# The second phase from attention on in two groups of chunks, with expert rows fetched meanwhile

### What is the reference?

```python
def chunk(x):                                   # x: 128 tokens x 1024
    q = (x @ w_q).reshape(PEER_CHUNK, PEER_HEADS, 2, PK_HALF)
    s = jnp.einsum('chpd,hpnd->chpn', q, sub_keys)
    st, it = lax.top_k(s, 16)                   # per half-head
    cand = (st[:, :, 0, :, None] + st[:, :, 1, None, :]).reshape(PEER_CHUNK, PEER_HEADS, -1)
    best, pos = lax.top_k(cand, 16)
    eidx = ...                                  # 8 heads x 16 = 128 experts for each token
    g = jax.nn.softmax(best, axis=-1)
    act = jax.nn.gelu(einsum('chkd,cd->chk', u_tab[eidx], x))
    return einsum('chk,chkd->cd', g * act, v_tab[eidx])
```

### Which lines change?

From attention on, phase 1 runs in two groups: latent chunk 1 alone, then chunks 2 to 4. Each group has its own gate, output, projection and expert-query stages and loads their weight tiles (20 of 1 MB) anew. The first group ends with the top 16 of chunk 1's half-heads; VectorE routes its eight heads inside the second group's attention. The five-slot stretch takes 128 u and 96 v rows of the context chunk and 64 u rows of chunk 1. The ring starts with chunk 1's other 64 u rows (in six slots, three for each half-head of the second group's `pq`), then 32 v rows of the context chunk, which TensorE adds up. Chunk 2's top 16 and sums of scores are taken in that `pq` stage.

```diff
+    groups = {0: ((0, NT[0]),), 1: ((0, 1), (1, NT[1]))}
+        for g, (t0, t1) in enumerate(groups[ph]):
+            output_tiles("ga", "ao", g)
+            for n in range(D // TC):
+                tile((ph, "out", n, g), (ph, "mix", n, t1 - 1))
+            for i in range(0, HP, 2):
+                tile((ph, "pq", i, g), (ph, "pq", i + 1, g))
...
+    FRONT_V, FRONT_U = 96, 64
+    FRONT_ROWS = SLOTS + FRONT_V + FRONT_U
-    EARLY_SLOTS, EARLY = 6, 36
-    EARLY_ROWS = 2
+    EARLY_SLOTS, EARLY = 6, SLOTS - FRONT_U
+    EARLY_ROWS = 3
+    first_turns = [("u", C1, k) for k in range(FRONT_U, SLOTS)] + [("v", 0, k) for k in range(FRONT_V, SLOTS)]
...
                 # VectorE, attention
-                    serve(4)
+                        if (ph, g) == (1, 1):
+                            for h in range(PH * i // len(qs), PH * (i + 1) // len(qs)):
+                                best_sums(C1, h)
+                                experts(C1, h, h + 1)
+                                ids(C1, h, h + 1)
+                                heads1[0] += 1
+                        else:
+                            serve(6)
...
-                serve(16)
-                merge("ga", "ao", KD)
+                    serve(12 if g else 4)
+                    merge("ga", "ao", KD * (1 + g), g, c0, c1, 8 if g else 2)
+                    if (ph, g) == (1, 1):
+                        routed(C1)
...
                 # VectorE, expert queries and scores
+                        elif g == 0:
+                            topk(C1, hp, full((ph, "sc", hp, g))[:, 0:P])
+                            free((ph, "sc", hp, g))
+                            serve(1)
                         else:
-                            dve.wait_ge(score_ready, hp + 1)
-                            topk(0, hp, scores_now[hp % 2])
+                            if hp % 2:
+                                dve.wait_ge(score_ready, hp + 1)
+                                route(C1 + 1, hp // 2)
+                            rows(EARLY_ROWS)
...
                 # VectorE, first step of the ring
+                    pieces = range(PH if step is steps[0] else 0, PIECES)
+                    for n, piece in enumerate(pieces):
                         route(step[0][1] + 1, piece)
-                        rows(left * (piece + 1) // PIECES - left * piece // PIECES)
+                        rows(left * (n + 1) // len(pieces) - left * n // len(pieces))
```

More of the change, by code:

```diff
@@ L81, in hybrid_step, with quads, first_quad @@
     AHEAD = 4
-    def quads(ph):
-        return [(n, kv) for kv in range(NKV) for n in range(NT[ph])]
+    groups = {0: ((0, NT[0]),), 1: ((0, 1), (1, NT[1]))}
+    def quads(ph, g):
+        return [(n, kv) for kv in range(NKV) for n in range(*groups[ph][g])]
+    def first_quad(ph, g):
+        return NKV * (CH0[ph] + groups[ph][g][0])
     unit(("vcols",), 0)
@@ L152, in hybrid_step @@
[L152 to L175, removed]
+        ada_after = {3 * i + 3: n for i, n in enumerate(ada_topk)}
+        for g, (t0, t1) in enumerate(groups[ph]):
+            qs = quads(ph, g)
+            for h in range(G):
+                unit((ph, "s", qs[0], h), h)
+            for i, q in enumerate(qs):
+                if i + 1 < len(qs):
+                    for h in range(G):
+                        unit((ph, "s", qs[i + 1], h), h)
+                unit((ph, "o", q), 6)
+                if i == len(qs) - 1:
+                    unit((ph, "ga", 0, g), 0)
+                for h in range(G):
+                    unit((ph, "pt", q, h), 4 + h % 2)
+                if i:
+                    unit((ph, "ot", qs[i - 1]), 7)
+            unit((ph, "ga", 1, g), 1)
+            unit((ph, "ot", qs[-1]), 7)
+            for m in range(2, AHEAD):
+                unit((ph, "ga", m, g), m)
+            output_units("ga", "ao", g)
+            def h2_units(t):
+                for i in range(2):
+                    unit((ph, "h2", t, i), 4 + 2 * (t % 2) + i)
+            for t in range(t0, t1):
+                for n in range(D // TC):
+                    unit((ph, "mix", n, t), n)
+                if t > t0:
+                    h2_units(t - 1)
+            h2_units(t1 - 1)
+            if ph == 0:
+                norm1_units(1)
+            sc_banks = 4 if (ph, g) == (1, 0) else 2
+            for hp in range(HP):
+                unit((ph, "pq", hp, g), 4 + hp % 2)
+                if hp:
+                    unit((ph, "sc", hp - 1, g), (hp - 1) % sc_banks)
+                    if ph == 0 and hp in ada_after:
+                        unit(("ada", ada_after[hp]), 2)
+            unit((ph, "sc", HP - 1, g), (HP - 1) % sc_banks)
@@ L212, in hybrid_step @@
             tile((ph, "q", h), (ph, "q", h + 1))
[L213 to L220, removed]
+        for g, (t0, t1) in enumerate(groups[ph]):
+            output_tiles("ga", "ao", g)
+            for n in range(D // TC):
+                tile((ph, "out", n, g), (ph, "mix", n, t1 - 1))
+            for i in range(0, HP, 2):
+                tile((ph, "pq", i, g), (ph, "pq", i + 1, g))
+                for hp in (i, i + 1):
+                    if ph == 0 and hp in ada_after:
+                        tile(("ada", ada_after[hp]), ("ada", ada_after[hp]))
     slot = {key: i % WR for i, key in enumerate(tiles)}
@@ L247, in hybrid_step @@
     DIAGS = 4
-    SOFT_AT = 96
+    SOFT_LAG = 22
+    FRONT_V, FRONT_U = 96, 64
+    FRONT_ROWS = SLOTS + FRONT_V + FRONT_U
     PIECES = PH + 4
-    EARLY_SLOTS, EARLY = 6, 36
-    EARLY_ROWS = 2
-    turns = [(*step[n % len(step)], n // len(step)) for step in steps for n in range(len(step) * SLOTS)]
+    EARLY_SLOTS, EARLY = 6, SLOTS - FRONT_U
+    EARLY_ROWS = 3
+    first_turns = [("u", C1, k) for k in range(FRONT_U, SLOTS)] + [("v", 0, k) for k in range(FRONT_V, SLOTS)]
+    step_turns = [first_turns] + [[(*step[n % len(step)], n // len(step)) for n in range(len(step) * SLOTS)]
+                                  for step in steps[1:]]
+    turns = [turn for part in step_turns for turn in part]
+    diffs_at, begin = {}, 0
+    for step, part in zip(steps, step_turns):
+        if step[0][0] == "u" and step[0][1] + 1 < NCH:
+            diffs_at[step[0][1] + 1] = begin + len(part) * PH // PIECES if begin else -SOFT_LAG
+        begin += len(part)
+    u_end = {c: n for n, (table, c, k) in enumerate(turns) if table == "u" and k == SLOTS - 1}
     taken = {"vector": 0, "tensor": 0}
@@ L272, in hybrid_step @@
     last_by_tensor = {c: k for (table, c, k), b in zip(turns, by) if b == "tensor"}
+    first_by_tensor = {c: SLOTS - len([1 for (_, c_, _), b in zip(turns, by) if b == "tensor" and c_ == c])
+                       if c == 0 else 0 for c in last_by_tensor}
     RING0 = 5
@@ L339, in hybrid_step @@
         ktok = sb("ktok", [P, KVW])
+        side = attn[:, at_cos:at_cos + 2 * N1]
+        side_v = side[:, 0:HP * TOPK].rearrange("p (h k) -> p h k", h=HP)
+        side_i = side[:, HP * TOPK:2 * HP * TOPK].bitcast(U32).rearrange("p (h k) -> p h k", h=HP)
+        side_hot = side[:, 2 * HP * TOPK:2 * HP * TOPK + TOPK * TOPK]
+        side_cand = ktok[:, 0:TOPK * TOPK]
         keysT = sb("keysT", [P, HP, NKEY])
@@ L435, in var2 @@
             return NT[0] + t if ph == 0 else 2 * NT[0] + NT[1] + t
-        o_units = [(ph, "o", q) for ph in PHASES for q in quads(ph)]
-        ot_units = [(ph, "ot", q) for ph in PHASES for q in quads(ph)]
+        o_units = [(ph, "o", q) for ph in PHASES for g in range(len(groups[ph])) for q in quads(ph, g)]
+        ot_units = [(ph, "ot", q) for ph, _, q in o_units]
         def values_done(eng, Q, h):
@@ L724, in score_units @@
                         close_unit(key, last)
[L726 to L772, removed]
@@ L804, in _ @@
-                turn_h2(NT[ph] - 1)
-                if ph == 0:
-                    norm1(1)
-                end_stage()
-                def scores(hp):
-                    pe.wait_ge(pq_ready, HP * ph + hp + 1)
-                    u = open_unit((ph, "sc", hp))
-                    for t in range(NT[ph]):
-                        last = nc.tensor.matmul(u[:, t * P:(t + 1) * P], pq_sb[hp % 2][:, t * P:(t + 1) * P],
-                                                keysT[:, hp, :], start=True, stop=True)
-                    close_unit((ph, "sc", hp), last)
@@ L817, in _ @@
-                for hp in range(HP):
-                    w = arrived((ph, "pq", hp - hp % 2))
-                    feature_unit((ph, "pq", hp), w, (hp % 2) * P, featT)
-                    if hp:
-                        scores(hp - 1)
-                        if ph == 0 and hp in ada_after:
-                            adaln(ada_after[hp])
-                scores(HP - 1)
-                if ph:
-                    pe.drain().then_inc(tiles_left, 1)
-                if ph == 0:
-                    pe.wait_ge(state_ready, 2 * LB)
-                    u = open_unit(("state",))
```

(168 more changed lines are left out.)

467 lines of the change are left out of this document (221 added, 246 removed).

### Where does the old version spend its time?

One profiled execution on the slowest core, in us unless ns is written; L12 is line 12 of the kernel. 1 busy time (PEld: TensorE's weight loads), 2 busy tenths in 40 slices (PEclk: granted clock), 3 DMA queues, 4 the chain that ended last, 5 costly groups with the idle time before them and its releaser, 6 DMA issues.

```text
span 2674.5 us, 19693 instructions
## 1 busy us (share of the span) xinstructions
PE 1912.5 (72%) x5863; PEld 938.1 (35%) x5863; DVE 1726.9 (65%) x3577; ACT 466.8 (17%) x1065; POOL 1412.1 (53%) x1284
## 2 busy tenths in 40 slices
PE   6779667989977897795001777667776677777776
PEld 2568543444336545552000222222222222222222
DVE  1331386977689778488999676657666554444555
ACT  0451202552004200111000111111111111111211
POOL 0000001325634556032877777777777877777775
PEclk9899788999988898898555999999999999999999
DMA  8657454658965798263987999999999999999998
GB/s 287 199 190 232 161 177 157 212 183 294 355 229 197 250 371 292 93 207 124 314 308 267 358 393 374 370 367 392 393 396 369 334 398 407 409 409 409 409 410 322
DMA packets 310372, 803.72 MB, mean 301 GB/s; under 512 B 23230, under 2 KB 142830, under 8 KB 310260
## 3 DMA queue, kind: packets, MB, share of 16 engines
q0 software_dynamic: 184320, 671.17, 67.1%
q1 hardware_dynamic: 125948, 131.31, 15.1%
HBM read 799.44 MB, written 2.94 MB: 300 GB/s over the span
## 4 chain that ended last, share of the span: by engine, by line
DVE 25%; POOL 22%; PE 21%; DMA 15%; issue 12%; ACT 3%; DVEq 1%; SPq 0%; ACTq 0%; PEldq 0%; POOLq 0%; PEld 0%
POOL big L1611 14%; PE bank L625 11%; DMA big<-in_peer_v_dram,eidx 7%; PE bank L843 5%; POOL attn L1611 4%; POOL ring_more L1611 3%; DVE big L1209 3%; ACT work L866 2%; DMA attn<-in_peer_v_dram,eidx 2%; PE bank L609 2%; DMA ring_more<-in_peer_u_dram,eidx 2%; DMA ring_more<-in_peer_v_dram,eidx 2%; DVE attn L1209 2%; PE bank L799 1%; DVE ring_more L1209 1%
## 5 line engine op out<-in xcount | busy, mean ns | idle before, releaser
L843 PE MATMUL bank<-big,work 128*128 128x512 f32 x1196 | 589.2, 618 | 439.2 <-ACT work L866 247.9
L625 PE MATMUL bank<-big 128*128 128x128 f32 (+1 forms) x2336 | 681.4, 454 | 64.2 <-DVEq L1095 30.3
L1209 DVE CUSTOM_DVE_ANT_0 big<-big,h_all 128x1024 f32<-128x1024 f32 x319 | 384.4, 1225 | 268.9 <-DMA big<-in_peer_u_dram,eidx 265.9
L625 PEld LDWEIGHTS bank<-big 128*128 128x128 f32 x2336 | 375.5, 203 | 357.1 <-issue 333.7
L843 PEld LDWEIGHTS bank<-big,work 128*128 128x128 f32 x1196 | 207.2, 191 | 819.6 <-issue 434.4
L1611 POOL DMA_INDIRECT big<-in_peer_u_dram,eidx x319 | 358.2, 1123 | 108.6 <-issue 96.3
L1611 POOL DMA_INDIRECT big<-in_peer_v_dram,eidx x341 | 357.3, 1048 | 106.0 <-issue 71.6
L1611 POOL DMA_INDIRECT h_all<-in_peer_u_dram,eidx x78 | 94.0, 1206 | 558.1 <-DVEq L1557 423.0
L866 ACT ACTIVATE work<-ident,gw 128x128 f32<-128x128 f32 x448 | 178.6, 401 | 966.9 <-PE bank L843 966.9
L843 PE MATMUL bank<-attn,work 128*128 128x512 f32 x400 | 196.2, 614 | 69.1 <-DMA attn<-in_peer_v_dram,eidx 56.3
L1611 POOL DMA_INDIRECT attn<-in_peer_u_dram,eidx x129 | 146.0, 1132 | 161.7 <-DVEq L1295 77.7
(11 more groups left out here) (210 smaller groups left out, 1944.7 us busy)
## 6 DMA issues: line engine op xcount, KB each, us to landing
big<-in_w_in_dram SPq DMA_DIRECT2D x44, 1024.0 KB, 6.6
big<-in_w_ada_dram SPq DMA_DIRECT2D x24, 1024.0 KB, 7.0
big<-in_peer_w_q_dram SPq DMA_DIRECT2D x16, 1024.0 KB, 5.6
big<-in_w_rnn_o_dram SPq DMA_DIRECT2D x8, 1024.0 KB, 8.7
big<-in_w_attn_o_dram SPq DMA_DIRECT2D x8, 1024.0 KB, 7.5
big<-in_w_out_dram SPq DMA_DIRECT2D x8, 1024.0 KB, 12.6
big<-in_peer_v_dram,eidx POOLq DMA_INDIRECT x341, 6.6
big<-in_peer_u_dram,eidx POOLq DMA_INDIRECT x319, 6.4
```

The source lines that it names most:

```text
L625: last = nc.tensor.matmul(u[:, 0:n], w[:, k, col:col + P], src[:, k, 0:n], start=(k == 0), stop=(k == KD - 1))
L843: last = nc.tensor.matmul(psum[2 * (c % 2) + i][:, :], diag[:, (n - 1) % DIAGS, :], ring[r][:, i * 512:(i + 1) * 512], start=(k == 0), sto ...
L1209: V.tensor_tensor_reduce(ring[r], ring[r], h2_all[:, c, :], 1.0, 0.0, ALU.mult, ALU.add, dots[:, k:k + 1]).then_inc(row_used["vector"], 1)
```

### How long did it take before?

| what | value |
|---|---|
| time, median of 3 runs | 2676.66 us (2672.95 to 2688.91) |
| profiled execution | 2677.07 us, span 2674.5 us |
| busy: TensorE, VectorE, ScalarE, GpSimd | 1912.5, 1726.9, 466.8, 1412.1 us |
| row transfers by GpSimd's queue | 671.17 MB, 67.1% of the DMA engines' span |
| all reads | 799.44 MB, 300 GB/s over the span |
| a u row on VectorE (319 of them) | 1225 ns |
| issue of a row by GpSimd (319 u rows) | 1123 ns |
| the chain that ended last | DVE 25%, POOL 22%, PE 21%, DMA 15%, issue 12% |

### What happened to the run time?

Change in run time: +1.6%.

The kernel became slower: 2724.76 us median of ten runs (2709.22 to 2733.06) against 2677.74 us (2672.95 to 2693.54), a ratio of 1.016 with a 95% interval of 1.0134 to 1.0185.

What follows compares the result with a forecast made beforehand. Limits were taken to alternate: VectorE in attention, transfers in gates, TensorE in scores, transfers alone after the dense part. Dense growth +155 us against a 128 us gain gave net +27 on 2674.5, about 2705 us; eight in ten 2645 to 2760.

Steps and rivals of the forecast that it cites:

- the likeliest of the three classes: Whole kernel: slower by over 1%, chance 0.48; within 1% had 0.30, faster by over 1% had 0.22.
- The pass: New first group, gates to end of scores: 132 us added, with 44 rows and 20 MB of weights read twice.
- Attention: Attention of phase 1: routing of eight heads, 55 us, replaces some 30 us of rows, so +25 us.
- The second gate stage: Second group's gate/output stage: 76 rows to serve instead of 64, at 58 in 113 us, so +23 us.
- The projection: Second group's projection, 78 us before: loses a quarter, -18 us.
- the scores: Second group's query/score stage: then held by VectorE, shrinks by only some 7 us.
- The sum for the dense end: End of the dense part: stage changes sum to +155 us, moving it from 1240 to 1395 us.
- The gain after the dense part: Behind the dense part: 938 rows left, 58 fewer, saves 78 us; another 50 from less loss; about 128 us.
- The loss: After the dense part, mostly the ring's first step: time beyond the rows' own falls from 91 to some 40 us.
- The strongest way to the other side: Second group's rows hide behind TensorE or first group takes only 85 us: both together, dense end near 1320, time 2630 us.

### Why was the prediction right?

The forecast was 2705 us, slower by some 27 us; it came to 2724.76 us, slower by 47 us, inside the range of 2645 to 2760 us and in the likeliest of the three classes, slower by over 1%. **The main cause of the outcome is the second, one-chunk pass through gates, projection and scores: it takes 135 us, still 88 us when its row services and seven eighths of its weights are taken away, and the second group's gates, projection and scores, with a quarter less work for TensorE, became only 24 us shorter in all.** The rows fetched early give part of the rest back: with the split kept and chunk 1's early fetch taken out the kernel took 2749.4 us, 71 us more than the kernel before, so they are worth some 25 of these.

Point by point, forecast against the trace of the change:

- The pass, priced at 132 us from the one-chunk pass of phase 0: 135 us. Right. With an eighth of the weights loaded it took 121 us, 14 less, and with the 44 rows left out as well 88 us, another 33 less.
- Attention, +25 us for eight heads' routing in place of rows: +26 us. Right.
- The second gate stage, +23 us for 76 services instead of 64: +18 us. Right in kind: it holds a quarter less of TensorE's work and is still longer, since the transfers set its length.
- The projection -18 us, the scores -7 us: -10 and -32 us. The score stage was taken to be held by VectorE. TensorE finishes its part in 96 us, and VectorE runs on behind it, to about 1398 us. The sum for the dense end, 1395 us, fits the end on VectorE; on TensorE, where before's 1240 us was read, it is 1372 us.
- The gain after the dense part, put at 128 us (58 rows fewer left to fetch, 78 us, and 50 us less lost at the ring's start): 105 us from TensorE's last score. This is the term that was mis-sized. At that moment 951 rows were left instead of the forecast 938, because VectorE, which empties the early slots, was still at work: 45 rows fewer than before, 61 us. The loss (what the rest of the span takes beyond 1.348 us for each row left) fell from 91 to 48 us instead of 40. The short dense end and the small gain are one miss seen twice, and cancel to 28 us in the profiled execution; by the dense end on VectorE, 1398 us, 939 rows are left and the remainder is 1304 us, against 1310 us forecast.
- The strongest way to the other side, 2630 us with a pass of 85 us and the second group's rows hidden behind TensorE: not met in either half. A pass that short (88 us) was seen only without rows and with an eighth of the weights, and that kernel took 2737 us, because its 44 rows came back in the ring. And in the second group's gates TensorE worked 76 of 131 us, so the rows were not hidden behind it.

The 20 us between the profiled execution and the median are not in that trace; the forecast hit that one execution nearly exactly (27 us against 28), which is partly luck, and missed the median by these 20, for which it has no term. Two places where executions of the same code differ were seen. Attention began at 787.8 us in one trace and at 801.6 us in another whose edits lie wholly behind it. And the time from the last score to the end was 1330 us in the change's trace and 1357 us in that of the kernel with an eighth of the first group's weights, whose ring is the same. There the ring itself was slower: between 1620 and 2600 us it issued 707 rows where the change's issued 728, 21 rows or 28 us.

```profile
1620.00:2600.00 980.00, 692.69 (x1414) 242.75 (x1415) 558.23 (x1087) 151.23 (x370) 764.59 (x707) 0.99 1.00 380
```

Whether the timed runs of the change lost their 20 us in the same way is not shown, and what sets the ring's pace was not found. Differences of some 10 us between the kernels tried are within it.

Why a pass costs so much, although the columns that TensorE computes are the same in sum: sixteen matmuls take 1.95 us on 128 columns and 5.33 us on 384, together 7.28, and took 7.03 us on 512. TensorE's work was split at little loss: from the gates to the last score it was busy 289 us before and 304 us in both groups. But a stage gives back its quarter only where TensorE sets its length. The scores did (128 us to 96 us). The gates did not: transfers at a share of 0.97 set their length, 1.9 to 2.0 us for each row fetched in four traces, and with 70 rows instead of 58 they grew. Attention did not: VectorE was its limit before and stayed it. And the new pass fills its own gaps no better: the transfers run at a share of 0.98 in it, and TensorE is busy 83 of its 135 us, waits for VectorE, for tiles, and at the end of each stage for everybody.

The early rows behave likewise. Rows and routing were not put into idle time but in line with the rest: 24 row services moved from the gates into attention made one 32 us shorter and the other 30 us longer. Fetches were meant to fill the transfers while TensorE computes; in the attention where chunk 1 is routed they ran at a share of 0.17, for VectorE, which empties the five slots, was routing.

### What carries over to other kernels?

Before a stage is run in two groups, ask of each of its stages which engine sets its length: only those bound by the work that is divided shrink with it, while the added pass costs its share of that work and its own waits for weights, rows and the ends of stages. Bringing work forward pays in full only if the engine that does it is idle there (here 44 rows served in the pass made it 33 us longer and the rest of the kernel some 60 us shorter); an engine that serves both the transfers' buffers and the new work delays the transfers exactly where they were to be filled. A stage already run once on a small group in the same trace is a good start for pricing it again: here it led to 132 us, and 135 were measured.

### What did the runs show of the hardware?

TensorE lost little on short operands: 122 ns a matmul on 128 columns, 333 ns on 384 and 439 ns on 512 (1.95, 5.33 and 7.03 us for sixteen, the first two in the change's trace, the third before it), though each has a weight load, of 203 ns in the mean, beside it.

```profile
910.04 1.95 PE L649 MATMUL bank<-big 128*128 128x128 f32 x16
...
1289.37 5.33 PE L649 MATMUL bank<-big 128*128 128x384 f32 x16
```

```profile
1129.53 7.03 PE L625 MATMUL bank<-big 128*128 128x512 f32 x16
```

The Trainium skill, "TensorE: Matmul & The Clock Gate", section "Back-to-back issue gap", says that in a stream of weight loads and matmuls both set the spacing, with about 81 ns at 128 columns and 131 ns at 512. By these two figures a matmul on 128 columns would take 62% of one on 512 (an estimate from the page), and splitting columns would have cost TensorE much more; in these float32 traces it takes 28%, and the measurement decides.

The ring moves 409 GB/s late and less before. Two stretches of the change's trace; VectorE's last routing ends at 2168 us, in the first of them:

```profile
2100.00:2300.00 200.00, 145.67 (x295) 51.33 (x293) 113.64 (x202) 31.39 (x78) 154.65 (x149) 0.98 1.00 390
2300.00:2500.00 200.00, 152.46 (x312) 52.84 (x312) 95.78 (x155) 30.96 (x78) 152.62 (x156) 1.00 1.03 409
```

149 rows become 156 in 200 us, while the share hardly moves. So the mean of 1.348 us a row (980 us for 727 rows before) fits the first of the two (1.34) and not the second (1.28). The end of routing is not enough to bring the faster pace: with the split kept and no rows of chunk 1 fetched early, the last routing ended at 2198 us, and the second stretch still moved 377 GB/s, with 144 rows.

```profile
2300.00:2500.00 200.00, 140.63 (x288) 48.78 (x288) 88.26 (x145) 28.73 (x72) 156.40 (x144) 1.00 0.99 377
```

What brings it stays open. A share near 1.00 so does not say how much the transfers move: between 1620 and 2600 us it was 0.99 to 1.01 in all traces, with 706 to 728 rows.
